# Down matmuls placed between up matmuls, three pairs behind, in an eight-core inference step

### What does this kernel compute?

```python
def layer(x, ...):
    ...
    mix = jax.nn.sigmoid(g_a) * yA + jax.nn.sigmoid(g_b) * yB
    x = x + mix @ w_out
    hf = rmsnorm(x, ffn_g)
    up = hf @ w_up                                  # 1024 -> 2 x 2816
    upc, ffn_buf_new = causal_dwconv(up, ffn_buf, fconv_w, fconv_b)   # width 3
    a, gt = jnp.split(upc, 2, axis=-1)
    x = x + (jax.nn.silu(a) * gt) @ w_down          # 2816 -> 1024
    ...
y = rmsnorm(x, final_norm_g)
```

### What does the change do?

The order of TensorE's work and of the panels in the ring is changed: from the fourth pair on, the matmuls of down panel i - 3 stand between those of up pair i, three down matmuls after every four contraction blocks, each 256 columns wide (QUARTERS). Up matmuls in these eight pairs stream 70 columns, those before still 96. Down panels 8, 9 and 10 follow behind the last up pair. The three down banks are held throughout, and the up pairs turn over the five others. ScalarE makes the first tap of the convolution (four activations a pair) and rounds down panel i in turn i; VectorE makes the residual of down panel i - 1 in turn i, ahead of its two taps.

```diff
@@ -90,11 +90,13 @@
 PK2_SIZE = _n
 
 
+LAG = 3
 PANELS = ([("glu", i) for i in range(8)] + [("k", i) for i in range((KEYB + 1) // 2)] + [("q", i) for i in range(4)]
           + [("v", i) for i in range(4)] + [("o", i) for i in range(4)] + [("ga", i) for i in range(4)]
           + [("gb", i) for i in range(4)] + [("co", i) for i in range(4)] + [("mo", i) for i in range(4)]
-          + [("out", i) for i in range(4)] + [("up", i) for i in range(KF)]
-          + [("down", i) for i in range(KF // 2)])
+          + [("out", i) for i in range(4)]
+          + [p for i in range(KF // 2) for p in [("down", i - LAG)] * (i >= LAG) + [("up", 2 * i), ("up", 2 * i + 1)]]
+          + [("down", i) for i in range(KF // 2 - LAG, KF // 2)])
 PANEL_AT = {p: i for i, p in enumerate(PANELS)}
 
 SPLIT = [p for p in PANELS if p[0] in ("v", "o", "ga", "gb", "co", "mo", "out")]
@@ -104,7 +106,9 @@
 
 PIECES = (slice(0, HALF), slice(HALF, HALF + HALF // 2), slice(HALF + HALF // 2, D))
 
-AHEAD = 4
+
+QUARTERS = tuple((0 if q < 2 else q - 1, slice(P * 2 * (q % 2) * (q < 2), P * 2 * (q % 2) * (q < 2) + 2 * P), slice(2 * P * q, 2 * P * (q + 1)))
+                 for q in range(4))
 
 FIRSTS = [p for p in PANELS if p[0] in ("q", "o", "v", "ga", "gb", "co", "mo", "up") and p[1] % 2 == 0 and p != ("up", 0)]
 FIRST_AT = {p: i for i, p in enumerate(FIRSTS)}
@@ -122,8 +126,26 @@
         + [("sx", b) for b in range(4, KB)] + [("kt", 1), ("v", 0), ("v", 1), ("o", 0), "Cp", ("o", 1)]
         + [("cn", i) for i in range(2 * NH)] + [("ga", 0), ("ga", 1), ("gb", 0), ("gb", 1), ("hT", 0), ("hT", 1)]
         + [("co", 0), ("co", 1), ("mo", 0), ("mo", 1), ("mT", 0), ("out", 0), ("mT", 1), ("out", 1), ("xT", 0)]
-        + [("up", 0), ("xT", 1), "r2"] + [("up", i) for i in range(1, KF // 2)] + [("down", i) for i in range(len(PIECES))])
-JOB_AT = {j: i for i, j in enumerate(JOBS)}
+        + [("up", 0), ("xT", 1), "r2"] + [("up", i) for i in range(1, LAG)] + [("down", i) for i in range(len(PIECES))]
+        + [("up", i) for i in range(LAG, KF // 2)])
+
+
+def banks():
+
+    of, turn, held = {}, {}, [0] * BANKS
+    for n, job in enumerate(JOBS):
+        kind, i = job[:2] if isinstance(job, tuple) else (job, 0)
+        b = n % BANKS
+        if kind == "down":
+            b = i
+        elif kind == "up" and i > 0:
+            b = len(PIECES) + (i - 1) % (BANKS - len(PIECES))
+        of[job], turn[job] = b, held[b]
+        held[b] += 1
+    return of, turn
+
+
+BANK_OF, TURN_OF = banks()
 
 
 def last_job_of(panel):
...
@@ -861,39 +880,60 @@
             pe.wait_ge(S["dg2_ready"], 1)
             claim(pe, "r2")
             filled(mm(of("r2")[:, 0:W], ones[0:W, :], dg[0:W, 0, :], start=True, stop=True), "r2")
-            for i in range(1, KF // 2):
-                two_panels("up", i, lambda panel, k: streamed(uc_pad, k))
-
-
-            for i in range(KF // 2):
-                if i == 0:
-                    for h in range(len(PIECES)):
-                        claim(pe, ("down", h))
+            def weights_down(i):
+
                 pe.wait_ge(S["downw_hi_ready"], i + 1)
                 pe.wait_ge(S["downw_lo_ready"], i + 1)
                 pe.wait_ge(S["act_hi_ready"], i + 1)
                 pe.wait_ge(S["act_lo_ready"], i + 1)
-                whi_d = down_places[i % DOWN_HI][:, :].rearrange("p (k c) -> p k c", k=2)
-                wlo_d = part(ring_rest, ("down", i), slice(0, PANEL)).rearrange("p (k c) -> p k c", k=2)
-                weights = [(whi_d, wlo_d)]
-                if i == KF // 2 - 2:
-
-                    before = (whi_d, wlo_d)
-                    continue
-                if i == KF // 2 - 1:
-                    weights = [before, (whi_d, wlo_d)]
+
+            def down_part(i, k, product, bank_at, place, cols):
+
+
+                b = 2 * i + k
+                hi = down_places[i % DOWN_HI][:, :].rearrange("p (k c) -> p k c", k=2)
+                lo = part(ring_rest, ("down", i), slice(0, PANEL)).rearrange("p (k c) -> p k c", k=2)
+                x, w = ((act_hi, hi), (act_hi, lo), (act_lo, hi))[product]
+                return mm(of(("down", bank_at))[0:W, place], x[:, b, :], w[:, k, cols],
+                          start=b == 0 and product == 0 and place.start == 0, stop=b == KF - 1 and product == 2)
+
+            for i in range(1, LAG):
+                two_panels("up", i, lambda panel, k: streamed(uc_pad, k))
+
+            for h in range(len(PIECES)):
+                claim(pe, ("down", h))
+            for i in range(LAG, KF // 2):
+                j = i - LAG
+                weights_down(j)
+                claim(pe, ("up", i))
+                for c in range(4):
+                    panel = ("up", 2 * i + c // 2)
+                    panel_ready(pe, panel)
+                    w = panel_at(panel).rearrange("p (k c) -> p k c", k=KB)
+                    for k in range(KB):
+                        t = mm(of(("up", i))[:, WN * c:WN * c + W], w[:, k, P * (c % 2):P * (c % 2) + P], hf[:, k, :],
+                               start=k == 0, stop=k == KB - 1)
+                        if k % 4 < 3:
+                            n = 6 * c + 3 * (k // 4) + k % 4
+                            d = down_part(j, n // 12, n % 3, *QUARTERS[n // 3 % 4])
+                    if c == 1:
+                        through(t, panel)
+                filled(t, ("up", i))
+                d.then_inc(S["down_used"], 1)
+
+            for i in range(KF // 2 - LAG, KF // 2 - 1):
+                weights_down(i)
                 for h, cols in enumerate(PIECES):
-                    out = of(("down", h))[0:W, 0:cols.stop - cols.start]
-                    for n, (hi, lo) in enumerate(weights):
-                        for k in range(2):
-                            b = 2 * (i + 1 - len(weights) + n) + k
-                            mm(out, act_hi[:, b, :], hi[:, k, cols], start=b == 0, stop=False)
-                            mm(out, act_hi[:, b, :], lo[:, k, cols], start=False, stop=False)
-                            t = mm(out, act_lo[:, b, :], hi[:, k, cols], start=False, stop=b == KF - 1)
-                    if i == KF // 2 - 1:
-                        filled(t, ("down", h))
-                if i < KF // 2 - 1:
-                    t.then_inc(S["down_used"], 1)
+                    for k in range(2):
+                        for product in range(3):
+                            t = down_part(i, k, product, h, slice(0, cols.stop - cols.start), cols)
+                t.then_inc(S["down_used"], 1)
+            weights_down(KF // 2 - 1)
+            for h, cols in enumerate(PIECES):
+                for k in range(2):
+                    for product in range(3):
+                        t = down_part(KF // 2 - 1, k, product, h, slice(0, cols.stop - cols.start), cols)
+                filled(t, ("down", h))
 
         @block.scalar
         def _(e):
@@ -1141,25 +1181,27 @@
             fn(rs2c[:, :], x1sums[:, 0:1], ACT.Sqrt, scale=1.0 / D, bias=epsc[0:W, 0:1]).then_inc(S["root2_ready"], 1)
             copy_out("r2", rs2[:, :], of("r2")[:, 0:W])
 
+            e.wait_ge(cs_out, 16)
             for i in range(KF // 2):
-                if i >= KF // 2 - AHEAD:
-                    round_down(i - (KF // 2 - AHEAD))
-                if i == KF // 2 - AHEAD:
-
-                    e.wait_ge(cs_out, 16)
+                taken(e, ("up", i))
+                for k in range(2):
+                    for c in range(2):
+                        t = fn(cva[:, i % 2, k, c, :], ub[:, 2 * i + k, c, 0:W], ACT.Identity,
+                               scale=ffn_w[:, 2 * i + k, c, 0:1], bias=ffn_b[:, 2 * i + k, c:c + 1])
+                t.then_inc(S["ftap_ready"], 1)
+                if i < KF // 2 - 1:
+                    round_down(i)
                 e.wait_ge(S["fconv_ready"], i + 1)
                 fn(sgf[:, :, :], cva[:, i % 2, :, 0, :], ACT.Sigmoid).then_inc(S["fsig_ready"], 1)
                 e.wait_ge(S["act_ready"], i + 1)
                 fn(act_hi[:, 2 * i:2 * i + 2, :], act[:, i % 2, :, :], ACT.Copy).then_inc(S["act_hi_ready"], 1)
-            round_down(AHEAD)
-
-            taken(e, ("up", KF // 2 - 1))
+                if i == KF // 2 - 2:
+                    round_down(KF // 2 - 1)
+
             rows = ub[:, :, :, :].rearrange("p i c t -> p (i c) t")
             link(fn(fto[:, 0, :, :], rows[:, :, WP - (FK - 1):WP], ACT.Copy))
             link(fn(fto[:, 1, :, :], rows[:, :, FPW - (FK - 1):FPW], ACT.Copy))
             e.dma_start(ffn_o, fto[:, :, :, :]).then_inc(outs_done, 16)
-            for i in range(AHEAD + 1, KF // 2):
-                round_down(i)
 
             for i, half in enumerate(PIECES):
                 e.wait_ge(S["x2_ready"], i + 1)
@@ -1532,23 +1574,22 @@
 
 
             for i in range(KF // 2):
-                if i > 0:
-                    rest_act(i - 1)
                 full(v, ("up", i))
                 out = outputs(("up", i))
```

(39 more changed lines are left out.)

### Where does the old version spend its time?

How to read it: one execution, slowest core, us unless ns; L and a number is a source line. 1 busy time by engine, 2 the same in 40 slices (tenths; PEclk the granted TensorE clock), 3 DMA queues, 4 the chain that set the end, 5 groups by cost and what they waited for, 6 DMA issues and landing times.

```text
span 377.8 us, 7569 instructions; the slowest of 8 cores (374.9 to 377.8 us)
## 1 busy us (share of the span) xinstructions
PE 355.0 (94%) x2850; PEld 337.6 (89%) x2850; DVE 231.3 (61%) x422; ACT 157.5 (42%) x228; POOL 66.4 (18%) x70
## 2 busy tenths in 40 slices
PE   2899699989999999999989999989999999999992
PEld 2899699989999997889979999989999999997872
DVE  1212785855264068468689789962456646899953
ACT  2010719361334104377994687622210100444824
POOL 0000068888898100000000000000000000000000
PEclk9999899989999999999999999999999999999997
DMA  6999999960326820017999999998999999999601
GB/s 127 350 320 333 343 317 327 323 233 2 113 79 201 291 101 2 1 16 266 295 272 290 292 322 337 338 343 281 320 343 341 351 325 291 299 289 305 219 0 31
DMA packets 14383, 90.94 MB, mean 241 GB/s; under 512 B 1776, under 2 KB 3184, under 8 KB 4108
## 3 DMA queue, kind: packets, MB, share of 16 engines
q1 hardware_dynamic: 13508, 88.21, 71.6%
q10 hardware_dynamic: 840, 2.25, 2.1%
HBM read 88.65 MB, written 1.81 MB: 239 GB/s over the span
## 4 chain that ended last, share of the span: by engine, by line
PE 70%; DMA 11%; DVE 8%; issue 5%; ACT 4%; SPq 1%; DVEq 0%; ACTq 0%
PE bank L515 25%; DMA xn_sb<-xn 9%; PE bank L544 5%; PE bank L545 4%; PE bank L546 4%; PE bank L737 4%; DVE ring_rest L1350 4%; PE bank L587 3%; PE bank L892 3%; PE bank L890 3%; PE bank L891 3%; PE bank L589 3%; PE bank L588 3%; DMA ring<-w_glu 2%; PE bank L698 2%
## 5 line engine op out<-in xcount | busy, mean ns | idle before, releaser
L1350 DVE TENSOR_TENSOR ring_rest<-ring,hi 128x2048 fp32r<-128x2048 f32 x37 | 83.4, 2287 | 7.4 <-ACT hi L947 5.9
L515 PE MATMUL bank<-uc,ring 128*128 128x96 f32 x640 | 71.7, 275 | 0.0
L515 PEld LDWEIGHTS bank<-uc,ring 128*128 128x128 f32 x640 | 71.5, 192 | 0.0
L947 ACT ACTIVATE hi<-ring 128x2048 fp32r<-128x2048 f32 x26 | 48.7, 1912 | 6.5 <-DMA ring<-w_out 4.4
L587 PE MATMUL bank<-xhi,whi 128*128 128x258 f32 x144 | 42.2, 293 | 0.0
L589 PE MATMUL bank<-xhi,wlo 128*128 128x258 f32 x144 | 41.5, 288 | 0.0
L588 PE MATMUL bank<-xlo,whi 128*128 128x258 f32 x144 | 41.4, 287 | 0.0
L515 PE MATMUL bank<-xog,ring 128*128 128x100 f32 x256 | 32.4, 294 | 4.8 <-DMA ring<-w_glu 4.8
L515 PEld LDWEIGHTS bank<-xog,ring 128*128 128x128 f32 x256 | 32.1, 210 | 5.2 <-issue 5.2
L1607 POOL TENSOR_TENSOR uc<-uc,ctmp 128x330 f32<-128x330 f32 x30 | 32.9, 1097 | 4.3
L1606 POOL TENSOR_TENSOR ctmp<-upad,pk_sb 128x330 f32<-128x330 f32 x30 | 29.3, 976 | 4.6 <-POOL uc L1607 0.5
(11 more groups left out here) (297 smaller groups left out, 688.1 us busy)
## 6 DMA issues: line engine op xcount, KB each, us to landing
ring<-w_up SPq DMA_DIRECT2D x22, 1024.0 KB, 9.6
ring<-w_down SPq DMA_DIRECT2D x11, 1024.0 KB, 7.2
ring<-w_glu SPq DMA_DIRECT2D x7, 1024.0 KB, 19.5
ring<-w_k SPq DMA_DIRECT2D x4, 1024.0 KB, 30.4
ring<-w_q SPq DMA_DIRECT2D x4, 1024.0 KB, 15.9
ring<-w_v SPq DMA_DIRECT2D x4, 1024.0 KB, 5.8
ring<-w_o SPq DMA_DIRECT2D x4, 1024.0 KB, 6.5
ring<-w_ga SPq DMA_DIRECT2D x4, 1024.0 KB, 6.0
```

What stands on the lines that cost most here:

```text
L515: t = mm(out[:, col:col + n], w[:, k, c * P:c * P + P], rhs(panel, k), start=k == 0, stop=k == KB - 1)
L947: fn(place(m)[0][:, :], panel_at(SPLIT[m]), ACT.Copy).then_inc(S["mixw_hi_ready"], 1)
L1350: return tt(dst, x, hi.bitcast(F32), ALU.subtract)
```

### How fast was the old version?

| | us |
|---|---|
| time, median of 3 | 378.8 |
| the profiled execution's own time | 379.33 |
| its span, slowest core (7) | 377.8 |
| spans of all cores | 374.9 to 377.8 |
| TensorE matmuls busy | 355.0 (94%) |
| TensorE weight loads busy | 337.6 (89%) |
| VectorE busy | 231.3 (61%) |
| ScalarE busy | 157.5 (42%) |
| DMA read | 88.65 MB, mean 239 GB/s in all |
| chain that ended last, matmul line of up | 25% of the span for the helper's line |

### What was expected?

The prediction took TensorE, busy without a gap from 268.4 us, to set the end: 378.8 us less 8.5 saved at seams plus 2.7 given back (about 2 waiting, 0.7 output pieces) makes 373.0 us, range 369.3 to 379.5.

### Faster or slower?

Change in run time: +0.89%.

The changed kernel takes 383.4 us (median of 4, 381.99 to 383.97) against 378.8: ratio 1.0089, interval 1.0065 to 1.0114. It is slower, where the prediction had 373.0 us. The quotient of the two medians is 1.012, so the loss is 3.4 us by the ratio and 4.6 by the medians. The profiled execution took 381.99 us, the least of the four; its slowest core (3) spans 380.4.

A forecast was written before the change was run, and what follows sets the result against it.

The forecast's parts named there:

- The saving on TensorE: 192 seams between up and down matmuls in eight mixed pairs: 0.03 to 0.053 us saved each, 8.5 us taken.
- the panels ahead in the ring should cover that: Mixed pairs: 3 MB in about 8.9 us, 350 GB/s, slightly over what was moved, is covered by panels already loaded.
- the sum: Whole kernel: 378.8 us before the change, less 8.5 saved, plus 2.7 given back, makes 373.0 us.
- rounding earlier: ScalarE's earlier rounding of down panels: said to lie off the path, with no time counted for it.
- The wait ahead of the last panels: Behind the last up: down 10 needs a 7.6 us chain, downs 8 and 9 cover 5.6, TensorE waits about 2 us.
- the prediction's chain: Last pair: taps and products 2.7 us, residual 2.3, eviction 0.6, ScalarE's tap 1.2, activation's rounding 0.8; 7.6 us.
- The output pieces: End of kernel: last panel no longer merged with the one before, VectorE gets its pieces closer together, about 0.7 us lost.
- The prediction's way to the slower side: Seams hide nothing, each load waits out the pass before; saving zero, tail's wait stays: 381.5 us; slower in all 0.17.

### Why was the prediction wrong?

**The saving on TensorE was right.** The prediction priced a down matmul set between up matmuls at 0.03 to 0.053 us saved, 8.5 us in all. Measured: eight up passes and three down matmuls repeat every 1.10 us in place of 1.24, which is 0.046 each and 8.8 us for 192. With the up matmuls streaming 96 columns in place of 70 it was 0.027, near the 0.03 that the prediction had read where ups of 96 columns meet the first down. The Trainium skill (TensorE: Matmul & The Clock Gate, section LDWEIGHTS (loading the stationary operand)) has a weight load cost its columns / 1.2 ns; worked out from that, an estimate is 107 ns for 128 columns and 58 for 70. By that, the trace agrees: up loads follow each other at 0.11 us, down's take 0.07.

**The step that failed: "the panels ahead in the ring should cover that".** The prediction saw that a mixed pair asks 3 MB in about 8.9 us and counted only whether TensorE would find its panels. It nearly did: waits inside the mixed pairs came to 2 us, which the sum had at nothing. But ScalarE needs each down panel far ahead of TensorE, because it rounds panel i before it makes the sigmoid of pair i. For this user there was no panel ahead: from the fourth on, each down panel was issued only as its own turn on ScalarE could begin (panel 7 at 326.39, rounded at 339.11). ScalarE stood 41 us in eight waits for landings, where it stood 5.3 before the change, and VectorE 35 us for the sigmoid. So "rounding earlier", which the prediction put off the path, lay on it. The ring's places, held by down panels and loaded again in order, left the DMA idle too: no load was issued from 281.8 to 290.1 us, and from 285 to 300 us the DMA share fell to 0.80 (267 GB/s), where it was 1.01 (342 GB/s) before the change; from there to 350 it was 1.00. The Trainium skill (TensorE: Matmul & The Clock Gate, section Architectural detail: the array is 16× 32×32, not 1× 128×128) calls ScalarE's and VectorE's queues strict FIFO. The trace shows just that: for pair 8 VectorE had the sigmoid's input ready by 346.6, and the sigmoid started at 350.9, behind the rounding.

**The wait ahead of the last panels was mis-sized.** The prediction gave 2 us, from a chain of 7.6 us for the last activation against 5.6 us of two down panels. The chain measured 8.0 us, so by itself it would cost 2.4. But VectorE came to the last pair 5.3 us after its matmuls had ended: 3.1 us since the turns before it had been held up, and 2.2 for the residual of the panel before the last, which stands ahead in its order and which the prediction's chain left out. TensorE waited 0.75 + 2.36 + 4.47 = 7.6 us.

**The clock was not priced at all.** After the 4.5 us of standing still the granted clock was 0.52 during the last panel, that is the 1.2 GHz level in place of 2.4, and the panel took 5.0 us in place of 2.8. With sixteen extra matmuls in the idle time ahead of it, it ran at full clock and the kernel took 380.6 us in place of 383.4 (ratio to the kernel before 1.0050 in place of 1.0089).

**The output pieces** were priced at 0.7 us for coming closer together. From the start of the last matmul to the end of the span it took 7.7 us in place of 7.4, so 0.4 more, with the last panel at the low clock. With the extra matmuls and the full clock it took 8.5 us, 1.2 more: the faster panel hands its pieces to VectorE faster than VectorE takes them, which gives back 0.8 of the 2.2 us that the clock had won.

**The main cause of the slower time** is the late activation of the last pairs, held back above all by landings of down panels in ScalarE's program order, in a stretch where nothing is left for TensorE to do meanwhile. Before the change there were 30.7 us of down matmuls behind the last up; now there are 8.4, and they took 18.6. Loading only half of each down panel took the changed kernel from 383.4 to 377.1 us (ratio to the kernel before 1.0089 to 0.9957), while the same edit on the kernel before changed nothing (1.0003). That run kept every instruction of ScalarE and VectorE, so their work alone is not the cause. Rounding two of the last panels behind the activation of the last pair but one took it to 379.3 (1.0019), and both edits together to 376.5 (0.9920), not clear of half the bytes alone. With 3.5 us more of up matmuls in the mixed pairs (96 columns) the one execution took 381.6 us, no more than before that edit, since the last two down panels started where they had.

On core 3 against core 7 of before: the eight mixed pairs gave 6.7 us, the last three panels took 10.2 more, TensorE entered the stretch 1.4 us sooner (a moment that differs by 2 us or more between the cores of one execution), the last matmul ended some 2 us later and the span is 2.6 us longer. The medians differ by 4.6 us, these two executions by 2.7 (381.99 against 379.33): the traced one of the changed kernel was the shortest of its four, so the trace accounts for 2.7 us and the rest was not traced.

**What stays open:** how much of the landings' lateness is bandwidth and how much the ring's order of issue. With half the bytes of down ScalarE still stood 28 us for them, but the DMA share was still 0.97 there, so that run does not separate the two, and no run changed the order of issue alone. Nor did any run take the residual of the panel before the last out of VectorE's way. The prediction's way to the slower side was that nothing is hidden at the seams (381.5 us); the time came close to it for quite another reason.

### What carries over to other kernels?

Work interleaved to fill one engine also takes away the reserve of work that hid the latency behind it: ask what TensorE does while the last activation, its rounding and the last weights come, and price a fall of its clock with the wait. When an in-order engine serves two streams, do not let the one that must wait for a load stand ahead of the one that feeds the next stage. A loader's lead has to be counted for the earliest user of a panel (here the rounding), not for the matmul.

### What did the runs show of the hardware?

- A two-pass up matmul costs 0.111 us a pass with 96 as with 100 columns where another 128-column load follows. Where a 70-column load follows, the columns count: by the repeats, each down matmul set between saves 0.046 us with up matmuls of 70 columns and 0.027 with 96.
- Shorter stops cost clock too. In the run with the extra matmuls TensorE stood 2.33 us ahead of down 9, at 360.7 its 512-column matmuls went from 0.23 to 0.42 us apart, and down 9 took 4.4 us. In the changed kernel on core 3 a stop of 2.36 us in the same place cost nothing: down 9 ran at clock 1.00. On core 2 of that same execution a stop of 2.29 us did: down 9 began at the 1.2 GHz level (clock 0.50 from 357.5 to 360.3 us, its 512-column matmuls 0.43 us apart):

```profile
357.78 0.67 PE L897 MATMUL bank<-hi,act_hi 128*70 128x512 f32 x1 [2.29 <-DVE act_lo L1392]
358.25 0.63 PE L897 MATMUL bank<-ring_rest,act_hi 128*70 128x512 f32 x1
```

So the length of a stop alone did not decide it.
